# Strassen's seven products in place of eight for eight gate groups of a float32 encoder layer

**Profiler page.** The page is one execution under the profiler, slowest core; times in us unless marked ns, Lnnn a source line. Parts: engine busy times, 40 slices in busy tenths (PEclk is TensorE's granted clock), DMA queues, the critical chain, the costliest instruction groups (busy, mean ns, idle before and its releaser), DMA issues.

```text
span 2042.8 us, 25478 instructions
## 1 busy us (share of the span) xinstructions
PE 1993.4 (98%) x9070; PEld 1658.4 (81%) x9070; DVE 682.3 (33%) x943; ACT 716.8 (35%) x1241; POOL 905.2 (44%) x683
## 2 busy tenths in 40 slices
PE   7999999999999999999999999899999999999996
PEld 6888888888888888888888878788888888888885
DVE  4100000000455647363456545781010250111344
ACT  6322232222353434433344444422222222333333
POOL 2444444444454545454452332154444454444452
PEclk9999999999999999999999999999999999999998
DMA  6533333433223323342352421343333343224232
GB/s 246 178 122 104 123 123 105 143 123 110 96 83 117 109 87 118 98 144 83 107 151 84 145 85 59 147 179 127 113 112 123 123 182 107 84 103 187 102 103 103
DMA packets 128688, 247.06 MB, mean 121 GB/s; under 512 B 15053, under 2 KB 40309, under 8 KB 120565
## 3 DMA queue, kind: packets, MB, share of 16 engines
q1 hardware_dynamic: 116688, 185.09, 27.7%
q10 hardware_dynamic: 11941, 61.17, 7.8%
HBM read 214.26 MB, written 29.36 MB: 119 GB/s over the span
## 4 chain that ended last, share of the span: by engine, by line
issue 59%; POOL 38%; POOLq 1%; DVE 1%; PE 0%; ACT 0%; DVEq 0%
POOL wlo L362 38%; POOLq L361 1%; POOLq L358 0%; DVE x L1241 0%; PE ps L1252 0%; DVE x L1214 0%; DVE stage L1213 0%; DVE x L1244 0%; POOLq L362 0%; ACT stage L790 0%; DVEq L126 0%; DVE nrm L827 0%; DVE nrm L832 0%; DVE nrm L833 0%; DVE nrm L828 0%
## 5 line engine op out<-in xcount | busy, mean ns | idle before, releaser
L362 POOL TENSOR_TENSOR wlo<-raw,whi 128x512 fp32r<-128x512 f32 x672 | 903.9, 1348 | 1111.9 <-ACT whi L378 1111.4
L378 ACT ACTIVATE whi<-raw 128x512 fp32r<-128x512 f32 x672 | 422.2, 632 | 1200.4 <-PE ps L1252 1153.1
L1252 PE MATMUL ps<-hhi,whi 128*128 128x512 f32 x1408 | 548.2, 389 | 1.2 <-POOL wlo L362 1.2
L1252 PE MATMUL ps<-hhi,wlo 128*128 128x512 f32 x1408 | 547.7, 389 | 0.0
L1252 PE MATMUL ps<-hlo,whi 128*128 128x512 f32 x1408 | 547.7, 389 | 0.0
L1252 PEld LDWEIGHTS ps<-hhi,whi 128*128 128x128 f32 x1408 | 264.4, 188 | 56.5 <-POOL wlo L362 1.6
L1252 PEld LDWEIGHTS ps<-hlo,whi 128*128 128x128 f32 x1408 | 264.4, 188 | 55.1 <-issue 0.2
L1252 PEld LDWEIGHTS ps<-hhi,wlo 128*128 128x128 f32 x1408 | 264.3, 188 | 54.7
L912 DVE TENSOR_TENSOR stage<-ps,stage 128x512 f32<-128x512 f32 x16 | 11.1, 692 | 412.4 <-ACT stage L475 410.9
L1252 PE MATMUL ps<-lhi,whi 128*128 128x512 f32 x256 | 100.4, 392 | 2.5 <-DVE llo L821 2.5
L1252 PE MATMUL ps<-llo,whi 128*128 128x512 f32 x256 | 100.3, 392 | 0.0
(11 more groups left out here) (253 smaller groups left out, 2420.0 us busy)
## 6 DMA issues: line engine op xcount, KB each, us to landing
raw<-in_w_in SPq DMA_DIRECT2D x88, 1024.0 KB, 5.0
raw<-in_w_o_lru SPq DMA_DIRECT2D x16, 1024.0 KB, 4.9
raw<-in_w_o_mla SPq DMA_DIRECT2D x16, 1024.0 KB, 4.9
raw<-in_w_out SPq DMA_DIRECT2D x16, 1024.0 KB, 5.0
raw<-in_w_ple_gate SPq DMA_DIRECT2D x16, 1024.0 KB, 4.9
sig_scr<-stage ACTq DMA_DIRECT2D x8, 1024.0 KB, 7.0
raw<-in_w_kv_b SPq DMA_DIRECT2D x32, 256.0 KB, 4.0
stage<-sig_scr ACTq DMA_DIRECT2D x8, 1024.0 KB, 4.8
```

The source lines that it names most:

```text
L362: pool.tensor_tensor(wlo[:, k % RING], raw[:, k // RAWC, k % RAWC], whi[:, k % RING].bitcast(F32), ALU.subtract).then_inc(lo_ready, 1)
L378: act.activation(whi[:, c % RING], raw[:, c // RAWC % 2, c % RAWC], ACT.Copy).then_inc(hi_ready, 1)
L1252: return pe.matmul(o, l, r, start=start, stop=stop)
```

**Timings so far.**

| what | value |
|---|---|
| median of 3 runs | 2043.49 us |
| the profiled execution, its own time | 2044.64 us |
| its span, from first to last instruction | 2042.8 us |
| PE busy | 1993.4 us, 98% |
| PE weight loads busy | 1658.4 us, 81% |
| DVE, ACT, POOL busy | 682.3, 716.8, 905.2 us |
| mean granted clock of PE | 0.996 |

**Reference program.**

```python
h = rms_norm(x, attn_norm)                  # 512 x 2048
z = h @ w_in                                # 2048 x 11328
q_lat, kv_lat, k_rope_raw, g_mla, u_lru, g_lru, m_mla, m_lru = split(z)
y_mla = (attention(q_lat, kv_lat, k_rope_raw) * silu(g_mla)) @ w_o_mla
y_lru = (rglru(u_lru) * silu(g_lru)) @ w_o_lru
merged = sigmoid(m_mla) * y_mla + sigmoid(m_lru) * y_lru
x = x + merged @ w_out
x = x + (p @ w_ple) * sigmoid(rms_norm(x, ple_norm) @ w_ple_gate)
return rms_norm(x, final_norm)
```

**Modification.** Eight groups (the last four of the first six `m` groups and all four of `g_mla`) leave the chunk pipeline. They become 16 units of 256 output columns. A unit is a 2 by 2 block product: its weight rows are cut in pairs of 128-row tiles (index e), its 256 columns in two halves of 128 (index f), its tokens in two halves of 256. Of the eight half-size products of a block, Strassen's form (in Winograd's variant) makes seven, with sums of weight quarters (`T1` to `T4`), sums of input quarters (`shi`, `slo`) and sums of the seven results. A unit is done in 4 batches of 512 weight rows, 64 batches in all. A batch is 2 row pairs by 7 products by 3 (hi and lo) = 42 matmuls of 256 moving columns, each with its own 128x128 weights.

Per batch SP loads 512 KB in four DMAs of 128 KB into one of three `wblock`s, DVE makes four sums (`sum_step`), ACT copies three quarters and four sums to the high parts of `cut` (768 and 1024 elements a partition) and DVE makes the low parts (`low_step`). Per unit ACT copies one result (`copy_first`), DVE makes the result from the seven (`combine`, four instructions), ACT takes the sigmoid, DVE multiplies for `g_mla` (`gate`), ACT stores.

`wblock`, `tw1` and `cut2` lie on the memory of `raw`, `whi` and `wlo`; `swhole`, the whole input sums, lies on memory that the `ple` stores read. Of the two `m` groups that stay, the low parts are made by DVE (`chunk_lo`) in place of POOL, among the input sums (`sum_piece`, `sum_low`). The loads of `graw` and the `lru_lambda` table come after the 64 batches. The diff, without the declarations:

```diff
+        cuts, tws = (cut0, cut1, cut2), (tw0, tw1)
+        z = stage[:].rearrange("q m (e n) -> q (m e) n", e=2)
+
+
+        W11, W21, W22, T1, T3, T2, T4 = range(7)
+        PRODUCTS = (W11, W21, T2, T3, T1, T4, W22)
+
...
-            with sp.Fori(0, NG - 1) as i:
-                two_groups(C_M, i, ((w_in, i * (2 * W) + COL_M), (w_in, i * (2 * W) + (COL_M + W))))
-            with sp.Fori(0, NG // 2) as i:
-                two_groups(C_G, i, ((w_in, i * (2 * W) + COL_GMLA), (w_in, i * (2 * W) + (COL_GMLA + W))))
+            two_groups(C_M, 0, ((w_in, COL_M), (w_in, COL_M + W)))
...
+            for n in range(BATCHES):
+                u, j = n // 4, n % 4
+                col = COL_M + 2 * W + 2 * P * u if u < UNITS // 2 else COL_GMLA + 2 * P * (u - UNITS // 2)
+                if n < 3:
+                    sp.wait_ge(lo_ready, C_LRU - RAWC if n < 2 else C_LRU)
+                else:
+                    sp.wait_ge(cut_lo, n - 2)
+                    sp.wait_ge(cut_lo_part, n - 2)
+                for slot, (e, f) in enumerate(((0, 0), (1, 0), (1, 1), (0, 1))):
+                    sp.dma_start(quarters(n)[:, slot], w_in[4 * j * P:4 * (j + 1) * P, col + f * P:col + (f + 1) * P].rearrange(
+                        "(k e q) n -> q e k n", q=P, e=2)[:, e]).then_inc(block_landed[n % 3], 16)
+            sp.wait_ge(cut_lo, BATCHES)
             with sp.Fori(0, NG) as i:
...
+            low_parts(C_PLE, 0)
+            with pool.Fori(0, (C_END - C_LRU) // (2 * RAWC)) as i:
+                low_parts(C_LRU, i)
...
+            for g in range(2):
+                s = (g + 1) % 2
+                for k in range(KD):
+                    if g == 0 or k < KD - RING:
+                        split(C_M + RING + g * KD + k)
+                    n = g * KD + k - LAG
+                    if n >= 0 and n % 2 == 0 and n < 16:
+                        at = (slice(None), n // 4, slice(4 * (n // 2 % 2), 4 * (n // 2 % 2) + 4))
+                        act.wait_ge(s_whole, n // 2 + 1)
+                        act.activation(shi[at], swhole[at], ACT.Copy).then_inc(s_hi, 1)
+                act.wait_ge(chunk_used, C_M + (g + 1) * KD)
+                act.wait_ge(stage_stored, 16 * (NG + g))
...
+            def copy_first(u):
+
+                act.wait_ge(cut_used, 4 * (u + 1))
+                if u == 0:
+                    act.wait_ge(stage_stored, 16 * (NG + 2))
+                if u > UNITS // 2:
+                    act.wait_ge(z_done, u - UNITS // 2)
+                act.activation(z[:, 7], ps[:, 4 * ((u + 1) % 2), 0:H], ACT.Copy).then_inc(z_first, 1)
...
+            def sigmoid_unit(u):
+
+                act.wait_ge(z_ready, u + 1)
+                act.sem_inc(released[(u + 1) % 2], 1)
+                gate = u >= UNITS // 2
+                act.activation(z[:, 4:8] if gate else z[:, 0:4], z[:, 0:4], ACT.Sigmoid).then_inc(z_gate, 1)
...
+            def store_unit(u):
+
+                if u >= UNITS // 2:
+                    act.wait_ge(z_done, u - UNITS // 2 + 1)
+                else:
+                    act.wait_ge(z_gate, u + 1)
+                scr, g = unit_group(u)
+                act.dma_start(scr[g][:, 2 * (u % 2):2 * (u % 2) + 2], stage[:, 0:2]).then_inc(z_stored, 16)
...
+            for n in range(BATCHES + 5):
+                if n < BATCHES:
+                    cut = cuts[n % 3]
+                    if n == 0:
+                        act.wait_ge(s_lo, 16)
+                    if n == 2:
+                        act.wait_ge(chunk_used, C_LRU)
+                    if n >= 3:
+                        act.wait_ge(cut_used, n - 2)
+                    act.wait_ge(block_landed[n % 3], 64 * (n // 3 + 1))
+                    act.activation(cut[:, 0, W11:T1], quarters(n)[:, 0:3], ACT.Copy).then_inc(cut_whi, 1)
+                if n >= 6 and n % 4 == 2:
+                    copy_first(n // 4 - 1)
+                if n < BATCHES:
+                    act.wait_ge(sums_ready, n + 1)
+                    act.activation(cut[:, 0, T1:], tws[n % 2][:], ACT.Copy).then_inc(cut_thi, 1)
+                if n >= 7 and n % 4 == 3:
+                    sigmoid_unit(n // 4 - 1)
+                if n >= 8 and n % 4 == 0:
+                    store_unit(n // 4 - 2)
+
+            act.wait_ge(cut_used, BATCHES)
             for j, w in enumerate((w_rg, w_ig)):
                 act.dma_start(graw[:, :, j * P:(j + 1) * P], w.rearrange("h i j -> i h j")).then_inc(graw_landed, 16)
...
+            for c in range(C_LRU, C_LRU + RING):
+                split(c)
             act.wait_ge(sp_exp_asked, 1)
             act.activation(spt[:, 1], spt[:, 0], ACT.Exp, scale=-1.0).then_inc(sp_exp_ready, 1)
...
+            act.wait_ge(z_stored, 16 * UNITS)
...
+            def chunk_lo(c):
+
+                dve.wait_ge(hi_ready, c + 1)
+                dve.tensor_tensor(wlo[:, c % RING], raw[:, c // RAWC % 2, c % RAWC],
+                                  whi[:, c % RING].bitcast(F32), ALU.subtract).then_inc(lo_ready, 1)
...
+            def sum_piece(f, p):
...
+                    step(dve.tensor_tensor(at[:, f], part(hhi, ka, first), part(hhi, kb, second), ALU.subtract))
+                    step(dve.tensor_tensor(at[:, f], at[:, f], part(hlo, ka, first), ALU.add))
+                    step(dve.tensor_tensor(at[:, f], at[:, f], part(hlo, kb, second), ALU.subtract))
+                else:
+                    kk, op = (k, ALU.subtract) if f == 1 else (k2, ALU.add)
+                    step(dve.tensor_tensor(at[:, f], at[:, f - 1 if f == 1 else 1], part(hhi, kk, one), op))
+                    step(dve.tensor_tensor(at[:, f], at[:, f], part(hlo, kk, one), op))
+                if p % 2:
+                    signal(s_whole)
...
+                dve.wait_ge(s_hi, n // 2 + 1)
+                at = (slice(None), n // 4, slice(2 * (n % 4), 2 * (n % 4) + 2))
+                lo_of(slo[at], swhole[at], shi[at]).then_inc(s_lo, 1)
+
+            dve.wait_ge(stage_stored, 16 * NG)
+            for c in range(2 * KD):
+                chunk_lo(C_M + c)
+                if 3 <= c < 19:
+                    sum_piece((c - 3) // 4, (c - 3) % 4)
+                elif 19 <= c < 27:
+                    sum_low(2 * (c - 19))
+                    sum_low(2 * (c - 19) + 1)
...
+            def sum_step(n, k):
+
+                if n >= BATCHES:
+                    return
+                tw, w = tws[n % 2], quarters(n)
+                if k == 0:
+                    dve.wait_ge(block_landed[n % 3], 64 * (n // 3 + 1))
+                    if n == 1:
+                        dve.wait_ge(lo_ready, C_LRU)
+                    if n >= 2:
+                        dve.wait_ge(cut_lo, n - 1)
+                    dve.tensor_tensor(tw[:, 0:2], w[:, 0:3:2], w[:, 3:4].broadcast_to([P, 2, 2, P]), ALU.add).then_inc(sum_part, 1)
+                elif k == 1:
...
+                    dve.tensor_tensor(tw[:, 2], tw[:, 1], w[:, 0], ALU.add).then_inc(sum_part, 1)
...
+                    dve.tensor_tensor(tw[:, 3], tw[:, 2], w[:, 1], ALU.add).then_inc(sums_ready, 1)
...
+            def low_step(n, k):
...
+                if k == 0:
+                    dve.wait_ge(cut_whi, n + 1)
+                    lo_of(cut[:, 1, W11:T1], quarters(n)[:, 0:3], cut[:, 0, W11:T1]).then_inc(cut_lo_part, 1)
+                else:
+                    dve.wait_ge(cut_thi, n + 1)
+                    lo_of(cut[:, 1, T1:], tws[n % 2][:], cut[:, 0, T1:]).then_inc(cut_lo, 1)
...
+            def combine(n, k):
...
+                    if u:
+                        dve.wait_ge(z_stored, 16 * u)
+                    dve.tensor_tensor(z[:, 0:6:5], q[:, 1:3], z[:, 7:8].broadcast_to([P, 2, H]), ALU.add).then_inc(z_part, 1)
+                elif k == 1:
...
+                elif k == 2:
...
+                else:
...
+
...
+                    dve.tensor_tensor(z[:, 0:4], z[:, 0:4], z[:, 4:8], ALU.mult).then_inc(z_done, 1)
+
+            for n in range(BATCHES + 5):
+                sum_step(n, 0)
+                combine(n, 0)
+                low_step(n - 1, 0)
+                combine(n, 1)
+                sum_step(n, 1)
+                combine(n, 2)
+                low_step(n - 1, 1)
+                combine(n, 3)
+                gate(n)
+                sum_step(n, 2)
...
-            for c0, u0, pairs in ((C_M, U_M, NG - 1), (C_G, U_G, NG // 2)):
-                with pe.Fori(0, pairs) as i:
-                    for g in range(2):
-                        s = (g + 1) % 2
-                        claim(s, u0[s], i, 1)
-                        for k in range(KD):
-                            if g == 0 and c0 == C_M:
-                                pe.wait_ge(h_lo, k + 1)
-                            chunk(c0 + g * KD + k, features, s, hhi[:, k], hlo[:, k], k, KD, i, 2 * KD)
+            for g in range(2):
+                s = (g + 1) % 2
+                claim(s, U_M[s])
+                for k in range(KD):
+                    if g == 0:
+                        pe.wait_ge(h_lo, k + 1)
```

(71 more changed lines are left out.)

87 lines of the change are left out of this document (56 added, 31 removed).

**Effect.** New time over old: 1.0014, so close to no change.

| | kernel before | changed kernel |
|---|---|---|
| median of 20 runs, us | 2044.13 (2041.59 to 2046.88) | 2046.78 (2044.32 to 2050.56) |
| ratio | 1 | 1.0014, 95% interval 1.0008 to 1.0021 |
| span of the profiled execution, us | 2042.8 | 2048.4 |

The change is 0.14% slower: a real difference by its interval, and less than the 0.2% set as "no change". The forecast was 2047. The runs of the changed kernel fall in two groups by the granted clock of PE: 11 at 0.991 took 2044.3 to 2047.0 us, 9 at 0.988 or 0.989 took 2048.9 to 2050.6, and the profiled one, at 2050.56 us, is the slowest of the 20.

What follows compares the result with a forecast made beforehand. The prediction took PE alone to bound the rewritten groups; its terms -28.5 + 7.3 + 6.3 + 12.7 + 0.5 + 4.8 summed to +3.1 us, forecasting about 2047 us against the median, with a range of 2034 to 2074.

Steps and rivals of the forecast that it cites:

- Matmuls: In the eight rewritten groups: 2688 matmuls at 119 ns take 319.9 instead of 348.4 us, a gain of 28.5 us.
- The cheaper pace: Rival in the batches: a long run hides part of the fixed 12 ns, giving 2032 or 2023 us; chance 0.13.
- Start: At the first chunk near 47: DVE's low part waits for the stage's stores, so PE starts late, +7.3 us.
- Chunks to batches: Ahead of batch 0: its high parts stand on ACT behind the last group's sigmoids, +6.3 us.
- Batches to recurrence: After batch 63: shared memory and ACT's last unit keep recurrence chunks from being prepared early, +12.7 us.
- the late table: In the recurrence: ACT waits for the `lru_lambda` table after its first four chunks, +0.5 us.
- Clock: Behind each of the three stalls: eight matmuls at the low clock, 1.6 us per stall, +4.8 us, bounds 0 and 9.6.
- Inside the batches: Within a unit: DVE, ACT and loads fit under PE's 20.0 us with 1.0 us to spare, 0 added.
- the batch loop: Rival in the batches: load, sum and low part outlast PE's two batches, giving 2063 or 2095 us; chance 0.28.
- The rival of showing loads: Rival in the batches: each 256-column matmul pays 54 ns for its weight load, +145 us, 2192; chance 0.02 with any miscount.
- term 1: The matmul term for the rewritten groups: 119 ns per 256-column matmul, weight loads hidden at 110 ns, gain 28.5 us.

Runs made afterwards that it cites:

- the halves: Kernel before with every matmul of the eight groups as two of 256 columns, without the seven products: 2065.08 us, ratio 1.0104.
- the experiment that moved two of its steps: Changed kernel with ACT making the high parts of batches 0 and 1 ahead of the second group's sigmoids: 2040.74 us, ratio 0.9982.
- the three-seams kernel: Changed kernel with POOL's low parts back, batches 0 and 1 split before the sigmoids, the recurrence's first four chunks before the last unit: 2026.39 us.
- PE kept busy in the first gap: Changed kernel with 28 extra matmuls of 512 columns on PE in the idle time at the start: 2044.75 us, ratio 1.0001.
- the last version: Changed kernel with all three seams closed, two more recurrence chunks before the graw issues and two behind, waits at use: 2019.64 us, ratio 0.9886.

**Why the prediction was right.**

It was right in the time and in where it comes from. By its own terms:

- **Matmuls, -28.5 expected, -25.8 measured.** The mechanism (a fixed part of each matmul takes back almost half of the saving) is shown by the halves. The mis-sized number is the pace: 119 ns was taken from runs of two and three, whose starts the timeline rounds to 10 ns; the long run has 120.0. The cheaper pace did not come. Nor did the 38.0 us worked out from N / 2.4 + 2.5 ns (the Trainium skill, TensorE: Matmul & The Clock Gate, section Back-to-back issue gap): the traces have 227 and 120 ns where it gives 215.8 and 109.2, and the measurement decides.
- **Start, +7.3 expected, +7.3 measured.** The store's 4.2 us landing set it. The stall of 1.3 us that the kernel before had at 59, and that moving `graw` removed, is missing from the sum: the prediction took the makers of the chunks as always early.
- **Chunks to batches, +6.3, measured +6.2.** The chain is shown by its rows and by the experiment that moved two of its steps.
- **Batches to recurrence, +12.7, measured +11.4.** The term that fell short most is the `graw` issue: 3.4 us (482.40 to 485.75) in place of 4.3; the store's issue took 0.4 in place of 0.7. The +0.5 us for the late table does not follow from its own numbers: 14.5 against 1.9 + 10.9 + 1.6 for the slow start is +0.1. That wait did not come: ACT went on at 494.8, 5.3 us after DVE had got the exponential, where the chain of rows 7 has 8.8; why it was shorter was not tried.
- **Clock, +4.8, measured +6.9.** Two of three low stretches were longer than the one in rows 6; the upper bound (9.6) holds it.
- **Inside the batches, 0, measured 0.** The cover was thicker than worked out. The 4.0 us landing came from loads twice as large:

```profile
wblock<-in_w_in SPq DMA_DIRECT2D x256, 128.0 KB, 2.5
```

With 2.5 us the loop of two batches is 7.1 us and not 8.6, against PE's 10.1. And DVE is at 77% and not 88 to 94%, mostly since the prediction added durations where instructions overlap by some 0.08 us each. So the chance of 0.28 on the batch loop was too high.

The gain was put 2.7 us too high, the idle time 1.9 too high and the clock 2.1 too low, and two terms were missing (+0.6 and -1.3), so the terms read from the traces add up to +5.3 where the sum has +3.1. The medians moved by 2.65. That the point met the median to 0.2 us is luck, with 20 runs that spread over 6 us; that gain and loss nearly cancel is not.

The weight loads are not added to matmuls of 256 columns: of the 120 ns in the halves the columns take 107, which leaves at most 13 for anything else. The rival of showing loads was also priced wrongly: its 54 ns are what 128 moving columns need, while the pace that term 1 ascribes to the loads is 110 ns, which on top of each matmul would be +296 us. Of the Trainium skill, TensorE: Matmul & The Clock Gate, section The mechanism, the rule that loads overlap only where the row group differs does not agree with the 120 ns; the same section also names a load into a background weight buffer, and with that the traces agree.

**What to carry to other kernels.**

Price a blocked or Strassen form at the pace that half-size matmuls have in a trace, starts against starts: at 256 columns 120 ns against 227 at 512, an eighth fewer products saves 7.4% and not 12.5%. Then price each boundary between the old and the new pipeline: what shared memory, a moved engine or an in-order queue keeps from being made ahead costs PE idle time once per boundary, and 1.6 to 2.8 us for the low clock on top. Here three boundaries cost some 32 us, and 2688 matmuls gained 26. Moving a few instructions in ACT's order and giving POOL its low parts back made the kernel 1.1% faster than before. And look for stalls of the old kernel that the change takes away: here 1.3 us.

**What the runs showed of the hardware.**

- A matmul of 128x128 by N float32r columns starts 227 ns after the last at N = 512 and 120 ns at N = 256: the difference, 107 ns for 256 columns, is that of the columns, and some 13 ns are paid by each. At the low clock the distances are 0.43 us at 512 and 0.21 us at 256, in the ratio of the columns, with no such part to be seen.
- Issuing two loads of 1 MB in 512-byte pieces holds ACT for 3.4 us and more (482.40 to 485.75 in the changed kernel; in the three-seams kernel the second issue alone took 4.83). What sets it was not tried.
- After stops of 6 to 11 us the low clock lasted 3.3 to 6.1 us of work, and its length differed between two executions of the same code there (3.6 us in the changed kernel, 6.0 with PE kept busy in the first gap, both behind the third seam). After the stop of 4.7 us in the three-seams kernel it lasted 3.4 us. After the stop of 2.1 us in the same kernel and in the last version the granted clock was 1.00.
